# Folding the softmax factor ahead of the turn, and turning the value product over, in a sampled decoder's paged attention

### What does this kernel compute?

```
def masked_softmax(s, mask):
    s = where(mask, s, -inf)
    p = exp(s - max(s))
    return p / sum(p)

# differential attention (4 heads, two maps each), kind 0
s = einsum('nqhmd,nkhmd->nhmqk', q, k) * DK_A ** -0.5
p = masked_softmax(s, k_pos <= q_pos)
a = p[:, :, 0] - lam * p[:, :, 1]
o = einsum('nhqk,nkhe->nqhe', a, v)

# selected and window branch (2 groups of 2 heads, twice), kind 1
s = einsum('nqgrd,nkgd->ngrqk', q, k) * DH_B ** -0.5
p = masked_softmax(s, mask)
o = einsum('ngrqk,nkgd->nqgrd', p, v)
```

### What was edited?

`s_factor` now also writes a diagonal matrix, the identity times `rsum`, into `diag`, as the prompt's attention does. `s_turn` multiplies `pbuf` by that matrix instead of transposing it, so what comes out is turned and already divided by the row sums; it is an ordinary float32 matmul. `s_values` swaps its operands: the values are stationary (128 columns), 32 columns of `ptb` move, and the output comes out turned, in bank 6 or 7 by the parity of the unit. Its loops are swapped as well: block `s` outside, key block `b` inside. `so_scale` and `s_back` are gone; `so_keep` reads bank 6 or 7. The loops of PE and DVE are one iteration shorter.

```
             def s_turn(v):
-                pe.wait_ge(sp_ready, v + 1)
+                pe.wait_ge(sdiag_ready, v + 1)
                 if v >= 1:
                     pe.wait_ge(spt_kept, v)
                 for b in range(3):
                     m = P if b < 2 else TS
-                    mm = pe.transpose(ps[0:m, 5, b * P:(b + 1) * P], pbuf[:, v % 3, b * P:b * P + m], ident[:, :])
+                    mm = pe.matmul(ps[0:m, 5, b * P:(b + 1) * P], pbuf[:, v % 3, b * P:b * P + m], diag[:, v % 3, :], start=True, stop=True)
                 mm.then_inc(spt_mm, 1)

             def s_values(v):
                 pe.wait_ge(spt_kept, v + 1)
-                if v >= 1:
-                    pe.wait_ge(so_scaled, v)
-                for b in range(3):
-                    m = P if b < 2 else TS
-                    for s in range(4):
+                if v >= 2:
+                    pe.wait_ge(so_kept, v - 1)
+                for s in range(4):
+                    for b in range(3):
+                        m = P if b < 2 else TS
                         vals = cached_values(v, s, b) if b < 2 else new_values(v, s)
-                        mm = pe.matmul(ps[32 * s:32 * s + 32, 6, 0:P], ptb[0:m, v % 3, b * P + 32 * s:b * P + 32 * s + 32], vals,
+                        mm = pe.matmul(ps[:, 6 + v % 2, 32 * s:32 * s + 32], vals, ptb[0:m, v % 3, b * P + 32 * s:b * P + 32 * s + 32],
                                        start=b == 0, stop=b == 2)
                 mm.then_inc(spv_mm, 1)

-            def s_back(v):
-                pe.wait_ge(so_scaled, v + 1)
-                if v >= 1:
-                    pe.wait_ge(so_kept, v)
-                pe.transpose(ps[:, 7, 0:P], stok[:, v % 2, :], ident[:, :]).then_inc(sot_mm, 1)
...
             def s_factor(v):
                 dve.wait_ge(sp_ready, v + 1)
                 step(dve.reciprocal(rsum[:, v % 4:v % 4 + 1], sums[:, v % 4:v % 4 + 1]))
-
-            def so_scale(v):
+                if v >= 3:
+                    dve.wait_ge(spt_mm, v - 2)
+                dve.tensor_scalar(diag[:, v % 3, :], ident[:, :], rsum[:, v % 4:v % 4 + 1], None, ALU.mult).then_inc(sdiag_ready, 1)
+
+            def so_keep(v):
                 dve.wait_ge(spv_mm, v + 1)
-                if v >= 2:
-                    dve.wait_ge(sot_mm, v - 1)
-                dve.tensor_scalar(stok[:, v % 2, :], ps[:, 6, 0:P], rsum[:, v % 4:v % 4 + 1], None, ALU.mult).then_inc(so_scaled, 1)
-
-            def so_keep(v):
-                dve.wait_ge(sot_mm, v + 1)
                 dve.tensor_copy((osb if v % 2 else osa)[:, v // 2, :, :],
-                                ps[:, 7, 0:P].rearrange("p (s c) -> p s c", s=4)[:, :, 0:16]).then_inc(so_kept, 1)
+                                ps[:, 6 + v % 2, 0:P].rearrange("p (s c) -> p s c", s=4)[:, :, 0:16]).then_inc(so_kept, 1)
```

More of the change, by code:

```diff
@@ L241, in decoder_program @@
         diag = c2(3, P)
-        stok = diag[:, 0:2, :]
         ptb = Carve(mixer_scratch + 2 * (2 * SEQ + CL))(3, 512)
@@ L406, in decoder_program @@
         sp_ready = sem("sp_ready")
-        so_scaled = sem("so_scaled")
-        sot_mm = sem("sot_mm")
+        sdiag_ready = sem("sdiag_ready")
         spt_mm = sem("spt_mm")
@@ L1226, in s_values @@
                 pe.wait_ge(spt_kept, v + 1)
-                if v >= 1:
-                    pe.wait_ge(so_scaled, v)
-                for b in range(3):
-                    m = P if b < 2 else TS
-                    for s in range(4):
+                if v >= 2:
[3 more added lines that the diff above has]
+                        m = P if b < 2 else TS
                         vals = cached_values(v, s, b) if b < 2 else new_values(v, s)
-                        mm = pe.matmul(ps[32 * s:32 * s + 32, 6, 0:P], ptb[0:m, v % 3, b * P + 32 * s:b * P + 32 * s + 32], vals,
+                        mm = pe.matmul(ps[:, 6 + v % 2, 32 * s:32 * s + 32], vals, ptb[0:m, v % 3, b * P + 32 * s:b * P + 32 * s + 32],
                                        start=b == 0, stop=b == 2)
                 mm.then_inc(spv_mm, 1)
-            def s_back(v):
-                pe.wait_ge(so_scaled, v + 1)
-                if v >= 1:
-                    pe.wait_ge(so_kept, v)
-                pe.transpose(ps[:, 7, 0:P], stok[:, v % 2, :], ident[:, :]).then_inc(sot_mm, 1)
             pe.wait_ge(oc_kept, 1)
             pe.wait_ge(gb_kept, 1)
-            for v in range(2 * NS + 4):
+            for v in range(2 * NS + 3):
                 if v < 2 * NS:
@@ L1251, in _ @@
                     s_turn(v - 2)
-                if 3 <= v <= 2 * NS + 2:
+                if v >= 3:
                     s_values(v - 3)
-                if v >= 4:
-                    s_back(v - 4)
             def head_sums(layer):
@@ L2346, in _ @@
                     s_factor(v)
[L2347 to L2350, removed]
+                if v >= 3:
+                    so_keep(v - 3)
                 if v in (15, 17):
```

### What did one profiled run look like?

One profiled execution on the slowest core, in us unless ns is written; L12 is line 12 of the kernel. 1 busy time (PEld: TensorE's weight loads), 2 busy tenths in 40 slices (PEclk: granted clock), 3 DMA queues, 4 the chain that ended last, 5 costly groups with the idle time before them and its releaser, 6 DMA issues.

```text
span 2009.3 us, 31177 instructions
## 1 busy us (share of the span) xinstructions
PE 1893.0 (94%) x13411; PEld 1693.8 (84%) x13411; DVE 892.4 (44%) x1652; ACT 470.5 (23%) x746; POOL 78.4 (4%) x146
## 2 busy tenths in 40 slices
PE   5989999999977899999999899999999899999998
PEld 3767778867746899999999787788879899999997
DVE  3433332254324563545453523265554754545452
ACT  1512221134443321111111332111123211111111
POOL 1000001400030000000000000000000000000000
PEclk7889999689897999999999999776759999999998
DMA  9567664500052212222223454120204222222211
GB/s 356 194 219 236 203 206 124 201 2 1 22 188 65 85 64 84 84 84 84 84 84 125 153 189 147 43 69 31 77 29 148 64 85 84 84 84 84 84 63 47
DMA packets 160173, 218.72 MB, mean 109 GB/s; under 512 B 7271, under 2 KB 131198, under 8 KB 159630
## 3 DMA queue, kind: packets, MB, share of 16 engines
q1 hardware_dynamic: 148814, 177.52, 26.7%
q0 software_dynamic: 11264, 39.86, 5.7%
HBM read 199.66 MB, written 21.76 MB: 110 GB/s over the span
## 4 chain that ended last, share of the span: by engine, by line
PE 90%; DVE 6%; ACT 2%; issue 1%; DMA 1%; SPq 0%; ACTq 0%; DVEq 0%
PE ps L1348 14%; PE ps L1346 13%; PE ps L1345 13%; PE ps L1034 4%; PE ps L1036 4%; PE ps L1035 4%; PE ps L1460 2%; PE ps L909 2%; PE ps L1136 2%; PE ps L1122 2%; PE ps L1311 2%; PE ps L1314 2%; PE ps L1312 2%; PE ps L960 1%; PE ps L1475 1%; PE ps L1078 1%
## 5 line engine op out<-in xcount | busy, mean ns | idle before, releaser
L1345 PE MATMUL ps<-arena_r,wring_r 128*128 128x288 f32 x2048 | 570.3, 293 | 7.4 <-DVE hbuf_r L2112 7.4
L1348 PE MATMUL ps<-arena_r,wring_r 128*128 128x288 f32 x2048 | 439.8, 296 | 0.0
L1345 PEld LDWEIGHTS ps<-arena_r,wring_r 128*128 128x128 f32 x2048 | 386.1, 189 | 7.7 <-issue 7.7
L1348 PEld LDWEIGHTS ps<-arena_r,wring_r 128*128 128x128 f32 x2048 | 328.7, 189 | 0.0
L1346 PE MATMUL ps<-hbuf_r,wring_r 128*128 128x288 f32 x1024 | 286.3, 295 | 0.0
L1346 PE MATMUL ps<-arena_r,wring_r 128*128 128x288 f32 x1024 | 284.5, 294 | 0.0
L1815 ACT ACTIVATE wring_r<-wring 128x2048 fp32r<-128x2048 f32 x64 | 122.5, 1917 | 618.5 <-DMA wring<-in_mlp_w 618.5
L1346 PEld LDWEIGHTS ps<-hbuf_r,wring_r 128*128 128x128 f32 x1024 | 193.9, 189 | 0.0
L1346 PEld LDWEIGHTS ps<-arena_r,wring_r 128*128 128x128 f32 x1024 | 192.4, 188 | 0.0
L2447 DVE SCALAR_TENSOR_TENSOR xbuf<-ps,mod,xbuf 128x288 f32<-128x288 f32 (+1 forms) x128 | 56.1, 480 | 245.5 <-PE ps L1348 245.5
L1034 PE MATMUL ps<-wring_r,xbuf_r 128*128 128x512 f32 x360 | 149.6, 415 | 0.0
(11 more groups left out here) (375 smaller groups left out, 2801.4 us busy)
## 6 DMA issues: line engine op xcount, KB each, us to landing
wring<-in_mlp_w SPq DMA_DIRECT2D x64, 1024.0 KB, 5.2
arena<-in_ada_w SPq DMA_DIRECT2D x40, 1024.0 KB, 5.8
wring<-in_even_w_in SPq DMA_DIRECT2D x14, 1024.0 KB, 7.8
wring<-in_gla_w_in SPq DMA_DIRECT2D x12, 1024.0 KB, 5.4
wring<-in_ada_w SPq DMA_DIRECT2D x4, 2048.0 KB, 28.0
xbuf<-xspill SPq DMA_DIRECT2D x2, 2304.0 KB, 8.8
arena<-in_cache_cmp_kv POOLq DMA_DIRECT2D x16, 256.0 KB, 10.1
wring<-in_cache_diff_k POOLq DMA_DIRECT2D x16, 256.0 KB, 3.1
```

What stands on the lines that cost most here:

```text
L1345: pe.matmul(bank, hi, x_hi[:, k, cols], start=k == 0, stop=False)
L1348: mm = pe.matmul(bank, lo, x_hi[:, k, cols], start=False, stop=k == KC - 1)
```

### What were the times without the change?

| | us |
|---|---|
| median of three runs | 2010.81 (2004.76 to 2010.96) |
| the profiled execution | 2010.96 |
| its span, first to last instruction | 2009.3 |
| PE busy | 1893.0, 94% of the span |
| DVE busy | 892.4, 44% |
| ACT busy | 470.5, 23% |
| samples' attention, first turn of keys to the last kept output | 542.1 to 625.8 |
| mean granted TensorE clock | 0.916 |

### What did the forecast say?

Bound: a loop of three engines in the samples' attention, PE idle about a third of a unit. 2010.96 us plus 66 (stretch 142.5 instead of 76.8, with 0.3 for the first turn) gives 2077; range 2025 to 2100, 8 in 10.

### Did it help?

Run time went up by 3.2%.

The changed kernel takes 2073.86 us (median of four runs, 2069.48 to 2077.13) against 2009.7 us (four runs) of the kernel before: a ratio of 1.0317, 95% interval 1.0291 to 1.0342. It is slower by 64 us. All ratios here leave out runs in the chip's slower state, of which there is one, of 2096.97 us, in the sixth experiment. The profiled execution has a span of 2077.5 us, 68.2 more than the 2009.3 of the earlier trace rows.

A forecast was written before the change was run, and what follows sets the result against it.

The forecast's parts named there:

- a mixed clock: Samples' attention: clock falls during values, some dense parts lift it; unit 9.5 us, total 2045 to 2095, chance 0.65.
- The wait is covered.: Turn on PE: its wait for the diagonal, one iteration later, is covered by 4 us of other PE work.
- Loads of 128 columns at 0.109 us, and changes of rows on top; values 3.6 us.: Values on PE: passes cost 0.109 us, eight row changes a unit add drains; 3.6 us, without drains 2.62.
- Rivals 3 and 4: Values: row changes free, 2.62 us, total 2011 (chance 0.06); or passes at 0.04 us, near 1.0, total 1985 (0.05).
- idle weight loads of 0.2 us between 128 and 64 rows: Values in the changed profile: idle loads "by issue" of about 0.2 us expected where the array changes rows.
- The turn at 0.65 us.: Turn on PE: three two-pass matmuls, six passes, take 0.65 us, between 0.33 as transposes and 0.85 with a change of form.
- A unit of 6.05 us at full and 10.9 at half clock.: Samples' attention: keys, scores, turn and values sum to 6.05 us at full clock, against 4.83 before; 10.9 at half.
- The stretch from unit 3 on, 142.5 us.: From unit 3's keys to the last kept output: 13 units of 9.5 us, 18.2 and 0.5, instead of 76.8 us.
- 0.3 us before unit 3.: Start of the samples' attention: the first turn, ahead of unit 3, adds 0.3 us.
- The clock.: Samples' attention: granted clock falls during values, is lifted by some dense parts; unit between 8.1 and 10.9 us, 9.5 taken.
- Rival 1: Samples' attention: the clock stays full because no idle time is left; total 2027 us, chance 0.13.
- Which operand is stationary.: Values: the skill's advice makes the old form, 32 columns stationary, the cheap one; its 0.96 us was taken as support.

The follow-up runs named there:

- the sixth experiment: Kernel before the change with only the loops of its values swapped, head block outside and key block inside: 2067.5 us, ratio 1.0301.
- the wide moving side: Changed kernel with each pass of the values moving all 128 columns of the turned block instead of 32, kept by four copies: 2042.69 us, ratio 1.0177.
- the repaired version: Changed kernel with key block outside, all 128 columns moved in the values, and the turn's third matmul padded to 128 columns: 2018.27 us, ratio 1.0038.

### Why the prediction came out

Direction and size came out: 2077 was forecast, 2073.86 measured, and the case (a mixed clock) is the one that happened. By steps:

- *The wait is covered.* Right: a single wait of 0.2 us for the diagonal, PE busy all the time behind it.
- *Loads of 128 columns at 0.109 us, and changes of rows on top; values 3.6 us.* Right, 3.6 at the full clock (6.22 at the half one, forecast 6.4). The two prices were told apart by the order alone: 2.91 us with two changes. Rivals 3 and 4 are out. One sign was wrong: idle weight loads of 0.2 us between 128 and 64 rows don't show, the loads follow each other within 0.04 us (589.22 to 589.26), and the price stands in the longer block. The Trainium skill's rule that a change of tiling mode drains TensorE ("TensorEngine Tiling (Array Packing)", section Tiling Modes) holds here at 0.12 us a change.
- *The turn at 0.65 us.* This step failed. It measured 1.01 (1.77 at the half clock, forecast 1.25), above even the upper bound of 0.85. The third matmul has 64 columns of weights. As a transpose it changed nothing (three loads in 0.28 us); as a multiply it is another form, with a gap before it and one behind it. Padded to 128 columns the turn measured 0.66.
- *A unit of 6.05 us at full and 10.9 at half clock.* 0.82 + 0.93 + 1.01 + 3.6 = 6.4 and 1.55 + 1.64 + 1.77 + 6.22 = 11.2: too small by the turn, in part balanced at the half level by keys and values.
- *The stretch from unit 3 on, 142.5 us.* It measured 140.9 (553.1 to 694.0), by two errors of opposite sign: the units are dearer, and the clock was low less often than in the mean taken. With the measured units the stretch would be 13 x 6.36 + 5.5 + 4.6 + 3.6 + 0.5 = 97 at full and 13 x 11.2 + 9.6 + 8.0 + 6.2 + 0.5 = 170 at half clock; 140.9 lies 60% of the way, and I had taken about two thirds.
- *0.3 us before unit 3.* It was 4.1 (keys of unit 3 at 553.09 instead of 548.96). The first turn is 0.7 of this and its wait for the diagonal 0.2. The other 3.2 are the later start of the stage, which the change doesn't make. How much later the stage starts in the other executions isn't shown.
- *The clock.* That it would fall in the values was argued from L1078's stretch and is now shown by experiment: with the wide moving side the stage has 0.98. Rival 1, the full clock, would have been 2027 by the prediction. The Trainium skill's rule behind it ("TensorE: Matmul & The Clock Gate", section HAM oscillation: gaps without work let the clock fall) would have kept the full level; the trace disagrees, since the clock was 0.63 in a stage with 0.2 us of idle time in 140.9.
- *Which operand is stationary.* The Trainium skill ("TensorEngine Tiling (Array Packing)", section Performance Considerations) advises to make a moving side of 32 columns the stationary one, in column tiles. The kernel before did this; undoing it, with the new order, costs 2.6 us a unit at the full clock (3.6 instead of 0.96), and the repaired version (2018.27) still loses to the loosened wait alone (1981.88).

### What carries over to other kernels?

Price a swap of operands by the columns of weights and by what runs side by side, not by the elements moved: 24 passes cost 0.96 us as four parallel blocks of 32 columns, 2.9 to 3.1 as loads of 128 with two changes of rows, and 3.6 with eight. Look for the order first, since one swap of two loops cost about as much as the whole change. Read an edit from its stage, and not from the total alone: behind the stage the same code took 1370 to 1406 us. And where only a wait is in the way, loosen the wait (another bank, one unit later) before you change the arithmetic that it guards.

### What was not expected?

- A stage in which PE is never idle can run at the half clock, and more work on PE can make it faster: moving four times the columns took the stage from 148.8 to 114.6 us and the time from 2073.86 to 2042.69. Taking the multiplies of the turn out gained 2 us in the stage, at a lower clock.
- A float32 multiply with 64 columns of weights between others with 128 costs 0.35 us at the full clock and 0.53 at the half one; the same block as a transpose costs nothing extra (three loads in 0.28 us).
- Between 128 and 64 rows, one change costs 0.12 us with 32 columns moved. With 128 moved the block of six passes takes 1.05 instead of 0.89 us.
